# Constant products in TensorE's waits at three seams of a two-block transformer kernel

**Profile.** The page is one execution under the profiler, slowest core; times in us unless marked ns, Lnnn a source line. Parts: engine busy times, 40 slices in busy tenths (PEclk is TensorE's granted clock), DMA queues, the critical chain, the costliest instruction groups (busy, mean ns, idle before and its releaser), DMA issues.

```text
span 974.0 us, 12407 instructions
## 1 busy us (share of the span) xinstructions
PE 922.7 (95%) x5076; PEld 563.6 (58%) x5076; DVE 459.3 (47%) x983; ACT 250.7 (26%) x482; POOL 40.8 (4%) x39
## 2 busy tenths in 40 slices
PE   6999998998999999987999999999997999999995
PEld 5855667645444344337998866668886444444332
DVE  4454567635222222227488857855656222322224
ACT  2321234211000000016346564444442000000002
POOL 1002320100000000000000000000000000000000
PEclk9999999998999999999999999999998999999999
DMA  9353600376999999995662333334679999999993
GB/s 370 105 205 131 259 1 1 129 316 281 428 427 427 428 427 425 428 426 199 241 258 108 130 131 130 123 137 173 216 300 429 426 428 427 425 428 428 427 427 150
DMA packets 21071, 276.45 MB, mean 284 GB/s; under 512 B 2448, under 2 KB 2704, under 8 KB 3856
## 3 DMA queue, kind: packets, MB, share of 16 engines
q1 hardware_dynamic: 21008, 275.57, 69.1%
HBM read 274.51 MB, written 1.05 MB: 283 GB/s over the span
## 4 chain that ended last, share of the span: by engine, by line
PE 81%; DMA 9%; DVE 7%; ACT 1%; issue 1%; POOL 0%; POOLq 0%; SPq 0%; DVEq 0%; ACTq 0%
PE bank L1187 19%; PE bank L1203 9%; PE bank L667 6%; PE bank L710 4%; PE bank L712 4%; PE bank L711 4%; DMA weight_ring<-in_w_dn 3%; DMA more_slots<-in_w_dn 3%; PE bank L682 3%; PE bank L1389 3%; PE bank L1044 2%; PE bank L1158 2%; PE bank L745 2%; PE bank L746 2%; PE bank L747 2%; PE bank L1160 2%
## 5 line engine op out<-in xcount | busy, mean ns | idle before, releaser
L1187 PE MATMUL bank<-more_slots,experts 128*64 128x512 f32 x688 | 152.4, 593 | 0.2 <-DVE experts L1976 0.2
L1976 DVE TENSOR_TENSOR weight_rest<-weight_ring,w_hi 128x1024 fp32r<-128x1024 f32 (+1 forms) x72 | 83.8, 1193 | 51.1 <-ACT w_hi L1784 50.7
L1187 PEld LDWEIGHTS bank<-more_slots,experts 128*64 128x64 f32 x688 | 49.7, 137 | 93.9 <-issue 93.3
L1976 DVE TENSOR_TENSOR resid<-resid,bank 128x512 f32<-128x512 f32 x72 | 45.1, 682 | 82.5 <-PE bank L1224 73.7
L1784 ACT ACTIVATE w_hi<-weight_ring 128x1024 fp32r<-128x1024 f32 (+1 forms) x72 | 71.8, 1034 | 41.9 <-DMA weight_ring<-in_w_in 21.2
L1738 ACT ACTIVATE yg_hi<-bank 128x512 fp32r<-128x512 f32 x32 | 17.4, 594 | 251.9 <-PE bank L1203 251.9
L1203 PE MATMUL bank<-more_slots,experts 128*64 128x512 f32 x352 | 78.4, 595 | 1.1 <-DMA more_slots<-in_w_dn 1.1
L1984 DVE SCALAR_TENSOR_TENSOR experts<-experts,bank 128x512 f32<-128x512 f32 x32 | 22.9, 716 | 115.9 <-issue 64.4
L1187 PE MATMUL bank<-weight_ring,experts 128*64 128x512 f32 x336 | 75.2, 595 | 0.2 <-DVE experts L1976 0.2
L1976 DVE TENSOR_TENSOR yg_lo<-bank,yg_hi 128x512 fp32r<-128x512 f32 x32 | 20.6, 686 | 112.3 <-ACT yg_hi L1738 112.3
L710 PE MATMUL bank<-w_hi,x_lo 128*128 128x512 f32 (+1 forms) x176 | 69.0, 392 | 0.7 <-DVE x_lo L1984 0.7
(11 more groups left out here) (365 smaller groups left out, 1451.7 us busy)
## 6 DMA issues: line engine op xcount, KB each, us to landing
more_slots<-in_w_gu SPq DMA_DIRECT2D x43, 2048.0 KB, 20.3
more_slots<-in_w_dn SPq DMA_DIRECT2D x22, 2048.0 KB, 25.7
weight_ring<-in_w_gu SPq DMA_DIRECT2D x21, 2048.0 KB, 20.8
weight_ring<-in_w_dn SPq DMA_DIRECT2D x10, 2048.0 KB, 22.8
weight_ring<-in_w_mg SPq DMA_DIRECT2D x8, 2048.0 KB, 8.0
weight_ring<-in_w_in SPq DMA_DIRECT2D x6, 2048.0 KB, 9.5
weight_ring<-in_w_in_a SPq DMA_DIRECT2D x5, 2048.0 KB, 7.5
weight_ring<-in_w_out SPq DMA_DIRECT2D x4, 2048.0 KB, 7.7
```

Of the source, the lines that this page charges most:

```text
L1187: t = e.matmul(f.ap[H64[y], :], xg[:, 4 * h + d, 64 * y:64 * y + 64], w[:, y, d, :], start=h == 0 and d == 0, stop=h == 1 and d == 3)
L1976: return e.tensor_tensor(o, a, b, op)
```

**Timings so far.**

- measured, median: 974.27 us
- the profiled execution: 975.92 us, span 974.0 us
- TensorE busy: 922.7 us (95%)
- chain of waits: TensorE 81%, DMA 9%, VectorE 7%
- weights read from HBM: 274.51 MB
- granted clock, 220 to 228 us: 0.93, 0.50, 0.50, 0.50 in slices of 2 us
- granted clock, 442 to 448 us: 0.89, 0.50, 0.75
- granted clock, 746 to 754 us: 0.84, 0.50, 0.50, 0.50
- four passes of 512 columns at full clock (L1109, at 208.66): 1.72 us, so 0.43 each; a product of 32-bit data is two passes, and with 256 columns takes 0.43 us
- DMA, 775 to 930 us: busy share 1.01, 427 to 428 GB/s

**Reference program.**

```python
def block(x):                       # once for each of two blocks, with different mixers
    h = rms_norm(x, g1)
    x = x + mixers(h @ w_in) @ w_out
    xn = rms_norm(x, g2)
    g_idx = argmax(xn @ w_gr + b_gr)               # one of 4 groups
    top_v, top_i = top_k(expert_logits[g_idx], 2)  # two of its 4 experts
    for e in range(16):
        hdn = silu(xn @ w_gate[e]) * (xn @ w_up[e])
        y = y + gate[:, e] * (hdn @ w_down[e])
    return x + y
# the second block is followed by a last rms_norm
```

**Modification.** A helper `keep_busy` claims a bank and multiplies the identity with the first 256 columns of the constants; nobody reads the product, and TensorE itself marks the bank free. It is called at four places of each router, ahead of the last pair's scatter in each block, and once ahead of the second block's transposes.

```diff
+            def keep_busy(key, n):
+
+                f = claim(("idle",) + key, apart=True)
+                for _ in range(n):
+                    t = e.matmul(f.ap[:, 0:256], ident, consts[:, 0:256], start=True, stop=True)
+                t.then_inc(f.free, 1)
+
             def route(tag, m):
+                keep_busy(("added", tag), 2)
                 turn_for_router(tag, m, 1, 1)
+                keep_busy(("turned", tag), 2)
                 router_parts(tag, m, 1)
                 router_sum(tag, m, 1)
+                keep_busy(("ranked", tag), 3)
                 f = claim("places" + tag)
                 e.wait_ge(route_v.sem, route_v.at("mask0" + tag))
                 e.matmul(f.ap[:, 0:16], C("before"), m.mask[:, 0, :], start=True, stop=False)
...
                 e.matmul(f.ap[:, 32:48], C("ones"), m.mask[:, 1, :], start=False, stop=True).then_inc(f.full, 1)
+                keep_busy(("placed", tag), 3)
...
                     elif what == "scatter":
                         j, i = k
+                        if i == 0 and j == 0 and p == PAIRS - 1:
+                            keep_busy(("result", x.tag), 4)
                         if i == 0:
                             wait_read("result", p, j)
...
+            keep_busy(("scattered",), 9)
             fills = [claim(("hT2", k)) for k in range(0, KD, 2)]
             for i in range(NT):
                 e.wait_ge(normed.sem, normed.at(f"x2{i}"))
```

**Outcome.** New time over old: 1.0072, so slower.

The changed kernel took 982.05 us (median of 4 runs, 981.20 to 984.05) beside 974.86 us for the kernel before: a ratio of 1.0072, 95% interval 1.0055 to 1.009, or 7.2 us slower. The forecast was 979.3 us with 972.5 to 981. The profiled execution of the changed kernel took 981.2 us, its span is 979.3 us.

A forecast was written before the change was run, and what follows sets the result against it. The prediction had the second block held by a gapless weight stream, which passes the delay between the blocks on to the end. Terms -1.6 + 4.3 + 2.3 = +5.0 us gave 979.3 us, range 972.5 to 981.

The forecast's parts named there:

- both places of the loss: Nine products after the first block, +4.3 us; four at the very end of the second block, +2.3 us.
- The first router: First block's router: 32 gather passes at held clock finish 1.56 us sooner, first expert product follows them, gain kept: -1.6 us.
- The jump: Between the blocks: nine products start after the jump over unused overflow code, not in the idle time; +4.3 us.
- The last scatter: Second block's end: four products claim unread bank 5, wait for VectorE, take 1.71 us; scatter starts about 2.3 us later.
- The second router: Second block's router: same gain comes to nothing, as the last down products already wait 2.4 us for weights.
- The other side: Jump over before 440 us, nine fit idle 4.46 us and give 1.2; free end bank: about 971.5 us; faster 0.14.

**Why the prediction was wrong.**

The direction and both places of the loss were named rightly; the sum was too small, +5.0 us against a measured +7.2 (1.0055 to 1.009), and 982.05 us lies 1 us above the range. Two steps failed. The first router's gain of 1.6 us was taken to reach the experts whole, and 0.5 us did. The products ahead of the last scatter were priced at 2.3 us, and the last stage grew by 3.5. In the traces, from the second row norm of the first router on, the terms are -0.5, +4.5 and +3.5 us, and +0.6 for the rest.

**The main cause.** Most of the 7.2 us comes from two of the places where products were put. The nine products between the blocks stand behind a branch that skips unused code: alone, added to the kernel before, they cost 5.1 us; taken out of the changed kernel alone they gave back 2.5 us, to 979.53. The four ahead of the last scatter write a PSUM bank that holds the result still to be read: the last stage grows from 12.29 to 15.81 us, and with the same products in a bank already read it is 12.26 us and the kernel takes 979.12 us. Without the nine and with the bank already read, the changed kernel is at 1.0011 (0.9998 to 1.0023) of the time before.

**The jump, forecast at +4.3 us, measured at +4.5 in the trace.** The step was that TensorE began its transposes 1.3 us after their first input was there, so something other than data held it. That is right. The row alone doesn't show it, since the second input was ready at 443.14 us, just before the start at 443.25. But with the nine ahead of the branch the transposes came 1.8 us after the last of the normed rows; with them behind it TensorE was idle 4.0 to 4.5 us first and then ran them for 5.8 to 6.6 us, since the clock had fallen. These products read only constants, so no row was what they waited for. The idle time looked like 4.46 us free to be filled, but it can't be filled from behind the branch. That the size came out so close is partly luck: in three pairs of kernels that differ by the nine, the seam grew by 4.1, 4.8 and 5.5 us. In all eight traces a packet of the instruction queue q8 starts 2.5 to 2.9 us before TensorE does; with the nine ahead of the branch it starts only about 0.5 us before those products end. The Trainium skill ("Advanced Engine Details and Errata", Control Flow Timing) gives a compare-and-branch about 108 ns; seven of the eight traces show 4.0 to 4.7 us from the last product before this branch to the first behind it, so the page's figure isn't what the jump over the overflow code cost here. The same page (ISA Cache) states that code comes in lines of 16 KB; the q8 packets of the kernel before are 0.74 MB in 45, or 16 KB each, and agree. That the wait is for code is thus well supported, though no run here took the branch away.

**The last scatter, forecast at +2.3 us, measured at +3.5.** The bank was right: the products started at 965.47, and VectorE's read of the result ended at 965.41. The mis-sized term is the products and what follows. I took 1.71 us at full clock; the granted clock fell to 1.2 GHz while they ran, the four took 2.4 us, and the scatter behind them ran slowly too (clock 0.59 and 0.56 from 966 to 970 us). Set against VectorE's read of the result, the scatter began 2.6 us later than before, and the remaining 0.9 us is the slow scatter, which the forecast left out. With the products in a bank already read the clock was 1.00 there.

**The first router, forecast at -1.6 us, measured at -0.5.** The gather did gain: 5.28 us became 3.80. The step that failed is that the first expert product follows the gather. In the changed kernel it follows VectorE, which writes the gathered tiles out of PSUM one after the other (four in 2.48 us) once its own chain of gate sums is done. Counted from the second row norm, those reads began at 10.84 us before and at 10.72 after (228.63 and 225.69 us in the traces), so the four ran back to back behind the chain, and TensorE waited 0.96 us where it had waited 0.23. The stage took 13.25 to 13.27 us in the six kernels with the router products and 13.72 before.

**The second router, forecast at 0.** Its stage fell from 13.85 to 13.26 us, and the stage behind it grew from 204.72 to 205.14: the saving went into waiting for the weight stream, as forecast. Router and experts together took 218.57 us before and 218.40 after.

**The other side, 971.5 us.** It needed the jump to be over before 440 us and a free bank at the end. Neither held. With a free bank and without the nine the kernel still took 976.13 us: the first router gave only 0.5 us, and in that trace the clock stayed low for about 10 us around the jump and the stage behind the seam was 2.1 us longer than before.

What stays open: in the kernel with the router products alone (980.45 us) TensorE stood still for a second 3.14 us among the transposes, and the clock stayed low up to 453 us. A 16 KB packet of instructions moved in that stretch. Why this kernel ran dry there and its neighbours did not was not settled.

**What to carry to other kernels.**

Before filling a wait with idle work, ask what ends the wait and whether the filler can start before it: here the work behind the jump started only when the jump was over, and the work that claimed a full bank only when its reader was done. Here the fillers that started late were added in full, partly at the low clock. And a stage gains from a faster engine only up to the next engine's own chain; look at what that engine does in the same microseconds before booking the gain.

**What the runs showed of the hardware that was not expected.**

- A branch over skipped code left TensorE idle for 4.0 to 4.7 us in seven kernels, and for 2.30 us in the one with products queued ahead of it. VectorE has a branch of its own at this place and went on at once: in the kernel before its last add ended at 439.92 us and its next instruction began at 439.87.
- TensorE stood still a second time shortly after a jump, for 3.14 us after five transposes, with its inputs ready and a 16 KB instruction packet moving.
- The granted clock fell to 1.2 GHz after these waits even where TensorE was working again: it was 0.50 from 442 to 444 us while the nine products ran without a gap. How long it stayed low differed: to about 447 us in the kernel before, to 448 and to 453 us in two others. With nine products ahead of the branch it didn't fall at this seam, though TensorE was idle for 2.30 us.
- The first 218 us differed by up to 3.7 us between single executions, more than the effect of the router products. All of it arose in the first 64 weight products: in the windows of 12 to 14 us TensorE began 5 passes of 256 columns in the kernel before and 11 in the changed one.
